# Token halves through the last output slab, its norm and the first expert queries of a two-block transformer kernel

### What is the reference?

```python
mix = jnp.concatenate([y_conv, y_m], axis=-1) @ w_out[l]
h = layernorm(ALPHA * h + mix, ln1_g[l], ln1_b[l])
ff = peer_ffn(h, peer_wq[l], peer_keys[l], peer_u[l], peer_v[l])
h = layernorm(ALPHA * h + ff, ln2_g[l], ln2_b[l])

def peer_ffn(h, wq, keys, u, v):                       # for blocks of 128 tokens xt
    q = (xt @ wq).reshape(-1, 8, 2, 128)
    s = jnp.einsum('thpc,hpnc->thpn', q, keys)         # 2 x 128 key scores for each head
    sv, si = lax.top_k(s, 16)
    cand = sv[:, :, 0, :, None] + sv[:, :, 1, None, :]  # 16 x 16 sums
    top_s, top_j = lax.top_k(cand.reshape(-1, 8, 256), 16)
    eid = ...                                          # expert = si0 * 128 + si1 at top_j
    gate = jax.nn.softmax(top_s, axis=-1)
    act = jax.nn.gelu(jnp.einsum('thkd,td->thk', u[eid], xt))
    return jnp.einsum('thk,thkd->td', gate * act, v[eid])
```

### What was edited?

- The last output slab keeps all four of its units split at once: units 2 and 3 are split in place into the `raw` buffers. TensorE finishes the first token half, then does the second half in the order of units 2, 3, 0, 1.
- The residual sum and the layer norm run for each token half apart, the norm's wide operations by quarters of 512 columns, and TensorE turns each quarter as it comes.
- The first query slab is loaded by halves of 256 columns. Head 0 is computed with the tokens as output rows for the first half, turned and scored at once, then for the second half; head 1 follows with two units of its own. Both halves of the scores of head 0 have steps of their own (10 score steps in place of 8).
- The choice of step 0 stands ahead of the splits of head 1. All 16 dots of step 0 and the whole choice of step 1 stand within the three query slabs that are left; before, nine dots stood there and the choice of step 1 behind them.
- GpSimd starts step 1 with the first four `u` rows, and only then alternates `v` and `u` rows.
- The four turns of the keys move from the last output slab to the one before it.

The numbers of the square roots behind this place move by one, which is left out here, as are the new semaphores.

```diff
     PQ = at("PQ", 112, [DC, T])
     KR = at("KR", PH, [DC, P])
+    PQ0 = at("PQ0", PH + 48.5, [2, T])
+    Q0 = at("Q0", PH + 46, [TB, 2 * P])
     KX = at("KX", PH + 50.5, [DC, P])
     SC = at("SC", PH + 32, [TB, H, 2, NKEY])
     TK = PH + 58.5
...
         dve.tensor_tensor(wl[u % 2][:], raw[u][:], wh[u % 2][:].bitcast(F32),
                           ALU.subtract).then_inc(lo_full[u % 2], 1)
+    def held_hi(u):
+        return wh[u] if u < 2 else rawr[u - 2]
+    def held_lo(u):
+        return wl[u] if u < 2 else rawr[u]
+    def split_hi_held(act, s, u):
+        act.wait_ge(raw_full[u], (s + 1) * 16)
+        act.wait_ge(lo_full[u - 2], s * 2 + 1)
+        act.copy(held_hi(u)[:], raw[u][:]).then_inc(hi_full[u - 2], 1)
+    def split_lo_held(dve, s, u):
+        dve.wait_ge(hi_full[u - 2], s * 2 + 2)
+        dve.tensor_tensor(held_lo(u)[:], raw[u][:], held_hi(u)[:].bitcast(F32),
+                          ALU.subtract).then_inc(lo_full[u - 2], 1)
     def slab_ready(eng, s):
         eng.wait_ge(w_free[1], s * 2 + 2)
...
             m = mm_tokens(pe, u, buf, tb)
         return m
-    def mm_tokens(pe, u, buf, tb):
-        k = u % 2
+    def mm_tokens(pe, u, buf, tb, order=None):
+        hi, lo = (held_hi(u), held_lo(u)) if order else (wh[u % 2], wl[u % 2])
+        order = order or range(UNITS)
         o = tm_out(buf)
         y = slice(tb * P, tb * P + P)
         for c in range(UC):
             d = u * UC + c
-            pe.matmul(o[:, tb, :], XH[:, d, y], wh[k][:, c, :], start=d == 0, stop=False,
+            pe.matmul(o[:, tb, :], XH[:, d, y], hi[:, c, :], start=u == order[0] and c == 0, stop=False,
                       skip_group_check=True)
-            pe.matmul(o[:, tb, :], XH[:, d, y], wl[k][:, c, :], start=False, stop=False,
+            pe.matmul(o[:, tb, :], XH[:, d, y], lo[:, c, :], start=False, stop=False,
                       skip_group_check=True)
-            m = pe.matmul(o[:, tb, :], XL[:, d, y], wh[k][:, c, :], start=False,
-                          stop=d == DC - 1, skip_group_check=True)
+            m = pe.matmul(o[:, tb, :], XL[:, d, y], hi[:, c, :], start=False,
+                          stop=u == order[-1] and c == UC - 1, skip_group_check=True)
         return m
+    def narrow(w):
+        return w[:].rearrange("p c (a n) -> p (c a) n", n=2 * P)
     def bank4(b):
...
         for n in range(2 * H):
             sp.dma_start(KR[:, n, :], keys[n]).then_inc(S.keys_in, 16)
         stream(S_OUT + 2, w_view(inp["w_out"]), 2 * W, 2)
-        stream(S_WQ, w_view(inp["peer_wq"]), 0, 4)
+        wq = w_view(inp["peer_wq"])
+        for u in range(UNITS):
+            c = (u % 2) * 2 * UC
+            sp.wait_ge(w_free[u % 2], 2 * S_WQ - 1)
+            sp.wait_ge(lo_full[u % 2], (S_WQ - 1) * 2 + u // 2 + 1)
+            sp.dma_start(narrow(raw[u]), wq[:, c:c + 2 * UC, (u // 2) * 2 * P:(u // 2 + 1) * 2 * P]).then_inc(raw_full[u], 16)
+        stream(S_WQ + 1, wq, W, 3)
         w_in2 = w_view(inp["w_in_2"])
         for u in range(UNITS):
             load_unit(sp, S_IN2, u, w_in2[:, u * UC:(u + 1) * UC, 4 * W:5 * W])
-        sp.wait_ge(S.scores_cp, 8)
+        sp.wait_ge(S.scores_cp, 10)
         sp.dma_start(GAIN[:], row(inp["ln2_g"][0], D)).then_inc(S.norm_in, 16)
         sp.dma_start(BIAS[:], row(inp["ln2_b"][0], D)).then_inc(S.norm_in, 16)
         sp.wait_ge(S.uidx_ready, 2 * H)
...
             gather(last_buf(k), vidx[:, LAST % 2, :], k, inp["peer_v"][0], last_sem(k)[0])
         step(0, 0, True)
-        step(1, 1)
+        wait_alone(pool, S.uidx_ready, 2, S.pool_passed)
+        for k in range(RING):
+            u_row(1, 1, k, False)
+        for k in range(TOPK):
+            v_row(0, 0, k, True)
+            if k + RING < TOPK:
+                u_row(1, 1, k + RING, False)
         with pool.Fori(1, H - 1) as i:
             for tb in range(TB):
                 step(i * 2 + tb, tb)
...
             act.activation(lb0[:], lb0[:], ACT.Exp).then_inc(S.lb_exp, 1)
             act.activation(lb1[:], lb1[:], ACT.Exp).then_inc(S.lb_exp, 1)
-        run_slabs(act, split_hi, S_OUT, 4, plan([(1, 2, bound_exp), (3, 2, keys_turned)]), True)
+        run_slabs(act, split_hi, S_OUT, 3, plan([(1, 2, bound_exp), (2, 2, keys_turned)]), 2)
+        split_hi_held(act, S_OUT + 3, 2)
+        split_hi_held(act, S_OUT + 3, 3)
+        root(4, rstd[:, 0:1])
+        split_hi(act, S_WQ, 0)
+        x_hi(act, 1, 0, 4)
         split_hi(act, S_WQ, 1)
-        root(4, rstd[:])
-        x_hi(act, 1)
+        root(5, rstd[:, 1:2])
         def pq_out(s):
             slab_ready(act, s)
             j = s - S_WQ
             act.copy(PQ[:, 4 * j:4 * j + 4, :], cm_out(s % 2)).then_inc(evac[s % 2], 1)
-        def scores_out(q):
-            for tb in range(TB):
-                n = TB * q + tb
-                act.wait_ge(S.score_ps, n + 1)
-                act.copy(SC[:, tb, 2 * q:2 * q + 2, :, :],
-                         PS[:, 4 + n % 4, :].rearrange("p (h c k) -> p h c k", h=2, c=2)).then_inc(S.scores_cp, 1)
+        def pq_head():
+            slab_ready(act, S_WQ)
+            act.wait_ge(S.tm_ready, 4)
+            act.copy(PQ[:, 2:4, :], cm_out(0)[:, 0:2, :]).then_inc(evac[0], 1)
+        def q0_out(tb):
+            act.wait_ge(S.q0_ps, tb + 1)
+            act.copy(Q0[:, tb, :], PS[:, 4 + 2 * tb, 0:2 * P]).then_inc(S.q0_copied, 1)
+        def q0t_out(tb):
+            act.wait_ge(S.q0t_ps, tb + 1)
+            act.copy(PQ0[:, :, tb * P:tb * P + P],
+                     PS[:, 5 + 2 * tb, 0:2 * P].rearrange("p (c n) -> p c n", n=P)).then_inc(S.q0t_copied, 1)
+        def scores_out(n):
+            h, heads = SCORES[n]
+            act.wait_ge(S.score_ps, n + 1)
+            act.copy(SC[:, n % TB, h:h + heads, :, :],
+                     PS[:, 4 + n % 4, 0:heads * 2 * NKEY].rearrange("p (h c k) -> p h c k", h=heads, c=2)
+                     ).then_inc(S.scores_cp, 1)
         def soft(n, par):
             act.wait_ge(S.soft_arg, n + 1)
             act.activation(eexp[:], tops[:], ACT.Exp, bias=nmx[:, 0:1], accum_out=esum[:]).then_inc(S.soft_exp, 1)
-        act.wait_ge(S.tm_ready, 4)
-        run_slabs(act, split_hi, S_WQ, 4, plan(
-            each(pq_out, S_WQ, 4),
-            [(q + 1, 0, lambda q=q: scores_out(q)) for q in range(3)],
-            [(1, 2, lambda: soft(0, 0))]))
+        q0_out(0)
+        q0t_out(0)
+        scores_out(0)
+        x_hi(act, 1, 4, 8)
+        split_hi(act, S_WQ, 2)
+        soft(0, 0)
+        q0_out(1)
+        split_hi(act, S_WQ, 3)
+        q0t_out(1)
+        scores_out(1)
+        split_hi(act, S_WQ + 1, 0)
+        pq_head()
+        split_hi(act, S_WQ + 1, 1)
+        run_slabs(act, split_hi, S_WQ + 1, 3, plan(
+            each(pq_out, S_WQ + 1, 3),
+            [(q, 0, lambda n=n: scores_out(n)) for q in range(3) for n in (2 * q + 2, 2 * q + 3)],
+            [(2, 0, lambda: soft(1, 1))]))
         act.activation(adiag[:], ident[:], ACT.Copy, scale=ALPHA).then_inc(S.base_diag, 1)
-        scores_out(3)
+        scores_out(8)
+        scores_out(9)
         def weigh(n, tb, first=False, rows=range(TOPK)):
...
                     act.wait_ge(S.v_done, (n - 1) * TOPK + k + 1)
                 act.activation(diag[:, k, :], ident[:], ACT.Copy, scale=ew[:, tb, k:k + 1]).then_inc(S.diag_ready, 1)
-        soft(1, 1)
...
             link(dve.tensor_tensor(lb[:], lb0[:], lbs[:], ALU.mult))
             link(dve.tensor_scalar(omlb[:], lb[:], -1.0, 1.0, ALU.mult, ALU.add))
-        run_slabs(dve, split_lo, S_OUT, 4, plan(each(res_add(ALPHA), S_OUT, 4), [(1, 1, bound_arg), (2, 1, bound)]), True)
-        layer_norm(4, 48, S.tm_ready)
-        x_lead(1, S_WQ)
+        def first_norm(tb):
+            if tb == 0:
+                dve.wait_ge(S.out_half, 1)
+            else:
+                slab_ready(dve, S_OUT + 3)
+            r = RES[:, tb, 3 * W:4 * W]
+            link(dve.scalar_tensor_tensor(r, r, ALPHA, tm_out(1)[:, tb, :], ALU.mult, ALU.add),
+                 *([evac[1]] if tb else []))
+            link(row_stats(tb, 3))
+            link(dve.bn_aggr(mv[:, tb, :], stats[:, tb, :, :]))
+            inverse_root(4 + tb, rstd[:, tb:tb + 1], mv[:, tb, 1:2], LN_EPS)
+            dve.wait_ge(S.norm_in, 48)
+            for q in range(4):
+                y = slice(q * W, q * W + W)
+                dve.scalar_tensor_tensor(RES[:, tb, y], RES[:, tb, y], mv[:, tb, 0:1], GAIN[:, y], ALU.subtract,
+                                         ALU.mult).then_inc(S.h_centred, 1)
+            for q in range(4):
+                y = slice(q * W, q * W + W)
+                dve.wait_ge(S.h_centred, 4 * tb + q + 1)
+                dve.scalar_tensor_tensor(RES[:, tb, y], RES[:, tb, y], rstd[:, tb:tb + 1], BIAS[:, y], ALU.mult,
+                                         ALU.add).then_inc(S.h_ready, 1)
+        run_slabs(dve, split_lo, S_OUT, 3, plan(each(res_add(ALPHA), S_OUT, 3), [(1, 1, bound_arg), (2, 1, bound)]), 2)
```

(209 more changed lines are left out.)

### What did one profiled run look like?

One profiled execution on the slowest core, in us unless ns is written; L12 is line 12 of the kernel. 1 busy time (PEld: TensorE's weight loads), 2 busy tenths in 40 slices (PEclk: granted clock), 3 DMA queues, 4 the chain that ended last, 5 costly groups with the idle time before them and its releaser, 6 DMA issues.

```text
span 3091.2 us, 33223 instructions
## 1 busy us (share of the span) xinstructions
PE 2675.8 (87%) x12561; PEld 1917.1 (62%) x12561; DVE 1756.9 (57%) x2215; ACT 885.3 (29%) x957; POOL 545.2 (18%) x532
## 2 busy tenths in 40 slices
PE   6999998777777777777777689999999999999998
PEld 6999888622222222222222237998877888888886
DVE  5446556755555555555555555554656556565445
ACT  3433433301011111111111013534434444444443
POOL 0000000344333343333334530000000000000000
PEclk9999999899999999999999899999999999999999
DMA  6554563999999999999999994544454555555553
GB/s 229 171 170 161 180 227 139 382 419 421 421 422 422 422 422 422 422 422 422 422 422 422 422 368 150 164 163 151 136 191 159 187 188 189 189 188 190 192 192 146
DMA packets 220041, 859.95 MB, mean 278 GB/s; under 512 B 17616, under 2 KB 20016, under 8 KB 147120
## 3 DMA queue, kind: packets, MB, share of 16 engines
q0 software_dynamic: 73728, 536.90, 41.9%
q1 hardware_dynamic: 146224, 321.79, 31.1%
HBM read 856.54 MB, written 2.10 MB: 278 GB/s over the span
## 4 chain that ended last, share of the span: by engine, by line
PE 60%; DMA 29%; DVE 6%; issue 3%; ACT 1%; POOL 1%; POOLq 0%; DVEq 0%; ACTq 0%
DMA vb<-in_peer_v,vidx 28%; PE PS L478 11%; PE PS L1921 8%; PE PS L2083 7%; PE PS L480 5%; PE PS L507 5%; PE PS L511 5%; PE PS L509 5%; PE PS L524 4%; PE PS L528 4%; PE PS L526 4%; DMA ub<-in_peer_u,uidx 1%; DVE wl L412 1%; ACT wh L407 1%; DVE ub L1413 1%
## 5 line engine op out<-in xcount | busy, mean ns | idle before, releaser
L1921 PE MATMUL PS<-vb,diag 128*128 128x512 f32 x1920 | 899.8, 613 | 326.2 <-DMA vb<-in_peer_v,vidx 314.6
L412 DVE TENSOR_TENSOR wl<-raw,wh 128x2048 fp32r<-128x2048 f32 x292 | 669.3, 2292 | 729.0 <-ACT wh L407 728.6
L1921 PEld LDWEIGHTS PS<-vb,diag 128*128 128x128 f32 x1920 | 351.0, 192 | 875.0 <-issue 736.8
L1413 DVE CUSTOM_DVE_ANT_0 ub<-ub,RES 128x2048 f32<-128x2048 f32 x256 | 586.4, 2292 | 478.3 <-DMA ub<-in_peer_u,uidx 474.7
L407 ACT CAST wh<-raw 128x2048 fp32r<-128x2048 f32 x292 | 556.6, 1907 | 883.1 <-PE PS L511 290.5
L478 PE MATMUL PS<-XHL,wh 128*128 128x512 f32 x1408 | 488.2, 394 | 0.0
L507 PE MATMUL PS<-XHL,wh 128*128 128x256 f32 x1408 | 402.2, 286 | 8.5 <-DVE XHL L558 5.8
L511 PE MATMUL PS<-XHL,wl 128*128 128x256 f32 x1408 | 399.5, 284 | 0.0
L509 PE MATMUL PS<-XHL,wh 128*128 128x256 f32 x1408 | 399.4, 284 | 0.0
L480 PE MATMUL PS<-XHL,wl 128*128 128x256 f32 x1408 | 390.0, 277 | 0.0
L708 POOL DMA_INDIRECT ub<-in_peer_u,uidx x256 | 270.0, 1055 | 670.4 <-DVE uidx L1401 527.7
(11 more groups left out here) (316 smaller groups left out, 2149.2 us busy)
## 6 DMA issues: line engine op xcount, KB each, us to landing
raw<-in_w_in SPq DMA_DIRECT2D x112, 1024.0 KB, 5.1
raw<-in_w_ffn_gate SPq DMA_DIRECT2D x44, 1024.0 KB, 5.1
raw<-in_w_ffn_up SPq DMA_DIRECT2D x44, 1024.0 KB, 5.1
raw<-in_w_ffn_down SPq DMA_DIRECT2D x44, 1024.0 KB, 4.8
raw<-in_w_out SPq DMA_DIRECT2D x32, 1024.0 KB, 5.0
raw<-in_peer_wq SPq DMA_DIRECT2D x16, 1024.0 KB, 5.0
ub<-in_peer_u,uidx POOLq DMA_INDIRECT x256, 16.4
vb<-in_peer_v,vidx POOLq DMA_INDIRECT x244, 15.3
```

What stands on the lines that cost most here:

```text
L412: dve.tensor_tensor(wl[u % 2][:], raw[u][:], wh[u % 2][:].bitcast(F32), ALU.subtract).then_inc(lo_full[u % 2], 1)
L1413: dve.tensor_tensor_reduce(ub[k % RING][:], ub[k % RING][:], RES[:, tb, :], 1.0, 0.0, ALU.mult, ALU.add, dots[:, tb, k:k + 1]).then_inc(S. ...
L1921: m = pe.matmul(PS[:, 4 * tb + b, :], diag[:, k, :], vb[k % RING][:, b * W:(b + 1) * W], start=False, stop=False, skip_group_check=True)
```

### How fast was the old version?

| | |
|---|---|
| time, median of three | 3090.92 us |
| the profiled execution's own time | 3093.39 us |
| span of the profile | 3091.2 us |
| TensorE busy (PE) | 2675.8 us, 87% of the span |
| VectorE busy (DVE) | 1756.9 us, 57% |
| ScalarE busy (ACT) | 885.3 us, 29% |
| one dot of a `u` row on VectorE (L1413, 256 of them) | 2292 ns mean |
| one `wl` split on VectorE (L412, 292 of them) | 2292 ns mean |
| one `wh` rounding on ScalarE (L407, 292 of them) | 1907 ns mean |
| bytes moved by gathers, of all | 536.90 MB of 859.95 MB |

### What was predicted before the run?

Gathers were taken to bound the kernel from about 618 us; entering 16 us earlier, less one or two, gives about 14 us. Forecast 3077 us, range 3064 to 3091; faster by over 0.5% 0.46, within 0.5% 0.45, slower 0.09.

### Did it help?

The kernel needs nearly the same time, 0.25% less.

The kernel after takes 3083.98 us (median of 20 runs) against 3091.39 us of the kernel before (median of 20): a ratio of 0.9975, with a 95% interval of 0.9967 to 0.9983. It is 7.4 us faster, within half a per cent. In the profiles the last gathered row lands at 1853.25 us before (1845.38 + 7.87) and at 1845.23 us after (1837.57 + 7.66), 8.0 us earlier; this is the better measure of the place that the change touches, because far behind it the loop of the second block's wide layer took 440.4 us in six of the eight profiled executions of this document and 449 us in the other two, for a reason that was not looked into.

The account below looks back on a forecast made before the run.

Parts of the forecast that it names:

- the gathers bound the kernel and the change could only shift the entry: From about 618 us gathers bind, eight 1 MB rows per 19.87 us at 422 GB/s; an earlier entry gives a shift, not a rate.
- the first choice would be 32 us earlier and little of it would count: First choice near 500 us instead of 531.7; little reaches the query slabs' end, as head 1's splits wait behind that choice.
- the first query slab would end about where it did, and the slabs 4 us later for the packed VectorE: Three remaining slabs carry some 17 us more VectorE work, perhaps 4 showing as stalls; slabs end near 588 us, before near 584.
- The 21 us that the prediction called nearly idle on TensorE: Before the change, from the last output slab's end at 468.1 us to the first query slab's operands at 489.1.
- the second choice would come near 588 us and the other dots end 6 us later: Second choice comes about when the query slabs end, near 588 us, instead of 597.7; the rest of the dots end 6 us later.
- eight rows would be issued by 602 us instead of 618, worth 16 us, and so a gain of 14: Four u and four v rows issued by 602 us or so: 16 us, less one or two for two second-step u rows already used.
- The marker: The gather-bound stretch was taken to start when both rings are full, at 618.25 us before and 602 or so after.

### Why was the prediction right, and where its terms were off?

The kernel gained 7.4 us where about 14 were forecast; the range held it because it reached down to no gain at all.

**The main cause.** The kernel after is 7.4 us faster because GpSimd can ask for the first row that lies beyond the first step's sixteen `u` rows 11.1 us earlier: at 592.60 us instead of 603.69. In the kernel before that row stood behind the sixteenth `u` row, which waited until 601.17 us for a dot that VectorE took behind the second choice; in the kernel after the sixteenth is out at 587.07 us, and only the second choice is waited for, which itself comes 6.0 us earlier (591.7 us). By 700 us it had gathered 58.81 MB instead of 55.19, which is 8.6 us at 422 GB/s, and the last row landed 8.0 us earlier. From that first issue to the landing of the last gathered row it took 1247.8 to 1252.9 us in seven of the eight kernels profiled (the two and six variants), whatever had been changed in front of it, because soon behind it the DMA engines are full (421 to 434 GB/s from 600 to 615 us in the kernel after) and 496 rows are left. The eighth, 1256.6 us, had a 20.1 us wait of its own in the gather order. Making the second choice 10.9 us later in the kernel after, by repeating a part of it on VectorE, brought the last row back by 7.5 of the 8.0 us that it had gained. The full 11.1 us did not come through, as from 590 to 600 us the DMA engines were not yet full in the kernel after (307 and 365 GB/s, against 421 and 424 before).

**That the gathers bound the kernel and the change could only shift the entry: right.** The period stayed at 19.88 us for eight rows.

**That the first choice would be 32 us earlier and little of it would count: right.** It came 33.2 us earlier. With the early first choice kept, but the dots and the second choice put back where they stood before, the kernel took 1.0011 times the time of before (0.9998 to 1.0024). The early first choice is worth something only together with the packed dots: packing alone brought the last row 3.4 us forward, and packing with the token halves 8.0 us in the kernel after, or 10.1 us with the old gather order (by 700 us these two had gathered the same, 58.81 and 58.60 MB). The halves let all sixteen `u` rows of the first step be asked for by 587.07 us; with packing alone the last of them went out at 593.58.

**That the first query slab would end about where it did, and the slabs 4 us later for the packed VectorE: the sum nearly right, its parts wrong.** The last query copy started at 590.2 us instead of 584.4, 5.8 us later. But in the kernel after hardly any of this is packing: from the first query copy to the last it took 74.7 us, against 74.0 before. The delay is there with the token halves alone: the first query copy came at 515.8 us instead of 510.4, and the last split began 4.94 us later. Packing without the halves does stall the slabs, by the 4 us that were forecast (77.9 us from the first copy to the last). The 21 us that the prediction called nearly idle on TensorE were less than that: it waited 11.5 us (10.2 for the norm, 1.3 behind it) and began the first query slab at 485.2 us. The norm's wait was cut into many small ones, the largest of them 5.2 us for the splits of head 1, which stood on VectorE behind the first choice. With these two splits moved inside that choice, the wait fell to 1.6 us, the slabs ended 4.6 us earlier and the last row landed 7.0 us earlier, at 0.9960 of the time of before (0.9944 to 0.9976). TensorE's granted clock took part: from 500 to 505 us it was 0.50 of the full 2.4 GHz (1.2 GHz) in the kernel after, behind five us in which TensorE had been busy for 1.04; with the splits moved it had been busy for 3.40 of them, and the clock stayed at 1.00.

**That the second choice would come near 588 us and the other dots end 6 us later: close.** It came at 591.7 us, 3.7 us later than expected; the dots ended at 597.1, 5.4 us behind it.

**That eight rows would be issued by 602 us instead of 618, worth 16 us, and so a gain of 14: this is the term that was mis-sized.** The fourth `v` row was issued at 617.92 us. The prediction overlooked that in GpSimd's new order the second `v` row stands behind the fifth `u` row, which waits for the first dot of the second step, and that dot for a row that landed only at 604.4 us. The marker itself was wrong too. With the old gather order put back into the kernel after, the eighth row was issued at 604.72 us, and no more was gathered by 700 us (58.60 MB against 58.81), since at most five rows under way already filled the DMA engines from 600 to 610 us (434 and 424 GB/s). What counted was the number of rows asked for while they had room: three more `u` rows by 618 us, at 2.49 us each, are 7.5 us, about the measured gain.

The reading that would have given the size is that of the gaps in the engine that bounds the next stretch. The kernel before has one hole there, 161 GB/s from 600 to 605 us, and a slow fill behind it (378 and 349 GB/s from 610 to 620 us). The Trainium skill advises just this for kernels with several regimes (Perfetto Trace Analysis, Optimization Strategy): look for the gaps on the engine in question within the regime, and find what they wait for. The trace agrees: the last `u` row of the first step waited 4.92 us for a dot, until 601.17 us, and that dot stood on VectorE right behind the second choice (597.7 us), so the hole's wait was for these two, not for the first choice.

What stays open is how much the kernel before would gain by `v` rows alone in front; the one kernel that tried it stopped at a wait that its own order had made. It is also open why the last row lands up to 2 us earlier or later against the gathered bytes, which arises after 1750 us.

### What carries over to other kernels?

Where one engine's stretch bounds the time, ask which request opens it for good, and measure a change by when that request goes out: here the last row landed about 1250 us behind it in seven of eight kernels, while a choice that came 33 us earlier, ahead of it, gave nothing by itself. Splitting a serial stage into halves can turn one long wait into many short ones (here 14.5 us in six waits before, 16.4 us in twelve after): add up the waits of the engine behind it before and after. In an in-order queue, a request behind another one's wait waits along, so a new order needs a look at each wait in it.

### What did the hardware show that was not expected?

At most five gathered rows of 1 MB under way moved as much as up to eight: 434 and 424 GB/s from 600 to 610 us in the kernel after, and 424 and 436 in the same kernel with the old gather order, where eight had been asked for by 604.72 us. GpSimd's record for a gather of the same size lasted between 0.93 and 3.06 us in the stretch from 480 to 640 us of the kernels before and after.
